# Convolution layer of a four-layer trunk: attention units four steps sooner, half of their projection moved ahead, layer-norm sums of all groups first

## The diff under test

The attention units begin at step 6 in place of step 10, so that the loop has 39 steps in place of 43. The attention's projection of groups 0 and 1 (`opx`) is moved ahead of the layer-norm stage: group 0 into steps 32 to 34, group 1 behind the loop; its two weight blocks are loaded once more for that (`ws_early`). The layer-norm stage squares all groups into `hT`, chunk by chunk, computes the sums of all four groups on TensorE one after the other, and finishes group 0 before the mean and variance of groups 1 to 3; all subtractions of groups 1 to 3 are GpSimd's, four buffers in place of three take their results, and the eviction of a group's projection stands behind the multiplications of the next group. The two remaining groups of `opx` follow the mix projection; norm sums of groups 0 and 1 stand among them, those of groups 2 and 3 among the first up-projections.

```diff
+            W["ws_early", l] = [wview("wout%d" % l, 8, 12, i * 512, (i + 1) * 512) for i in range(2)]
...
-            return at("opx", (l, g, c))
+            return at("opm", (l, 31)) if KINDS[l] == 2 and g < 2 else at("opx", (l, g, c))
...
-    def opx_pe(pe, l, g, o):
-        wi = W["ws", l][o // 4]
-        b = next_bank()
+    def opx_pe(pe, l, g, o, b=None):
+        early = KINDS[l] == 2 and g < 2
+        wi = W["ws_early" if early else "ws", l][o // 4]
+        b = next_bank() if b is None else b
...
-        if o == 0 and g == 0:
+        if o == 0 and g == (2 if KINDS[l] == 2 else 0):
...
     def op_and_mlp_pe(pe, l):
-        for g in range(NG):
+        nm_at = {(2, 6): 0, (3, 4): 1} if KINDS[l] == 2 else {(g, 4): g - 1 for g in range(1, NG)}
+        for g in range(2 if KINDS[l] == 2 else 0, NG):
             for o in range(8):
-                if g > 0 and o == 4:
-                    nm_pe(pe, l, 1, g - 1, next_bank())
+                if (g, o) in nm_at:
+                    nm_pe(pe, l, 1, nm_at[g, o], next_bank())
                 opx_pe(pe, l, g, o)
         for hp in range(4):
             for n, (j, g) in enumerate(up_order(hp)):
                 if hp == 0 and n == 2:
+                    nm_pe(pe, l, 1, 2 if KINDS[l] == 2 else 3, next_bank())
+                if hp == 0 and n == 5 and KINDS[l] == 2:
                     nm_pe(pe, l, 1, 3, next_bank())
...
     def op_and_mlp_act(act, l):
-        for g in range(NG):
+        for g in range(3 if KINDS[l] == 2 else 4):
             nm_sq_act(act, l, 1, g)
             if g > 0:
                 nm_rs_act(act, l, 1, g - 1)
         for hp in range(4):
             for n, (j, g) in enumerate(up_order(hp)):
                 if hp == 0 and n == 1:
+                    nm_rs_act(act, l, 1, 2 if KINDS[l] == 2 else 3)
+                    if KINDS[l] == 2:
+                        nm_sq_act(act, l, 1, 3)
+                if hp == 0 and n == 4 and KINDS[l] == 2:
                     nm_rs_act(act, l, 1, 3)
...
     def op_and_mlp_dve(dve, l):
-        for g in range(NG):
+        lag = 2 if KINDS[l] == 2 else 1
+        for g in range(2 if KINDS[l] == 2 else 0, NG):
             for o in range(8):
                 opx_dve(dve, l, g, o)
-            if g > 0:
-                nm_h_dve(dve, l, 1, g - 1)
-        nm_h_dve(dve, l, 1, 3)
+            if g >= lag:
+                nm_h_dve(dve, l, 1, g - lag)
+        for g in range(NG - lag, NG):
+            nm_h_dve(dve, l, 1, g)
...
-    XA0 = 10
+    XA0 = 6
...
+    OPX_TAIL = {32: (0, 1, 2), 33: (3, 4, 5), 34: (6, 7)}
...
+            for k, o in enumerate(OPX_TAIL.get(n, ())):
+                opx_pe(pe, l, 0, o, (0, 1, 6)[k])
             if n == 0:
                 nm_pe(pe, l, 0, 3, 7)
+        for o in range(8):
+            opx_pe(pe, l, 1, o)
...
+            for o in OPX_TAIL.get(n, ()):
+                opx_dve(dve, l, 0, o)
             if n == 0:
                 nm_h_dve(dve, l, 0, 3)
+        for o in range(8):
+            opx_dve(dve, l, 1, o)
```

More of the change, by code:

```diff
@@ L751, in opx_pe @@
             *up("pe_opx", (l, g, o)))
-        if g == 3 and o % 4 == 3:
+        if g == (1 if early else 3) and o % 4 == 3:
             wl.done(wi, "pe_opx", (l, g, o))
@@ L889, in op_and_mlp_pool @@
         for g in range(NG):
-            load_until(pool, "pe_opx", (l, g, 0))
+            if KINDS[l] == 2 and g < 2:
+                load_until(pool, "pe_opm", (l, 31))
+            else:
+                load_until(pool, "pe_opx", (l, g, 0))
             nm_sq_pool(pool, l, 1, g)
@@ L1781, in cv_sp @@
         channels(7)
[L1785 to L1788, removed]
     LN_ENG = ("D", "P", "D", "A", "D", "P", "D", "A")
     ln_bank = {}
-    def ln_pe(pe, l, g):
-        L = ln_bufs(g)
+    def ln_sq(c, g):
[7 more added lines that the diff above has]
+    def ln_sums_pe(pe, l, g):
         b1, b2 = next_bank(), next_bank()
@@ L1798, in ln_pe @@
         for c in range(8):
-            if g == 0:
-                pe.wait_ge(*at("yl%d" % c, 0))
-        acc(pe, ps[:, b1, :], [(onesb, mt(c, g)) for c in range(8)]).then_inc(*up("pe_lns", g))
+            pe.wait_ge(*at("yl%d" % c, 0))
+            ins = pe.e.matmul(ps[:, b1, :], onesb, mt(c, g), start=c == 0, stop=c == 7)
+        ins.then_inc(*up("pe_lns", g))
         pe.wait_ge(*hold(b2, "lnvar", g))
@@ L1804, in ln_pe @@
             pe.wait_ge(*at("lnsq" + LN_ENG[c], (g, c)))
-            ins = pe.e.matmul(ps[:, b2, :], onesb, L["sq"][c], start=c == 0, stop=c == 7)
+            ins = pe.e.matmul(ps[:, b2, :], onesb, ln_sq(c, g), start=c == 0, stop=c == 7)
         ins.then_inc(*up("pe_lnq", g))
-    def ln_act(act, l, g):
-        L = ln_bufs(g)
-        b1, b2 = ln_bank[g]
+    def ln_sq_act(act, l):
+        act.wait_ge(*at("pe_xP", (l, 15)))
         for c in range(8):
@@ L1813, in ln_act @@
                 act.wait_ge(*at("yl%d" % c, 0))
[L1814 to L1830, removed]
+                for g in range(NG):
+                    act.e.activation(ln_sq(c, g), mt(c, g), AF.Square).then_inc(*up("lnsqA", (g, c)))
+    def ln_sq_dve(dve, l):
+        dve.wait_ge(*at("pe_xP", (l, 15)))
         for c in range(8):
@@ L1833, in ln_dve @@
                 dve.wait_ge(*at("yl%d" % c, 0))
-                if g >= 2:
-                    dve.wait_ge(*at("cvsilu", (l, g - 2, 7)))
-                dve.e.tensor_tensor(L["sq"][c], mt(c, g), mt(c, g), ALU.mult).then_inc(*up("lnsqD", (g, c)))
+                for g in range(NG):
+                    dve.e.tensor_tensor(ln_sq(c, g), mt(c, g), mt(c, g), ALU.mult).then_inc(*up("lnsqD", (g, c)))
+    def ln_sq_pool(pool, l):
+        pool.wait_ge(*at("pe_xP", (l, 15)))
+        for c in range(8):
+            if LN_ENG[c] == "P":
+                pool.wait_ge(*at("yl%d" % c, 0))
+                for g in range(NG):
+                    pool.e.tensor_tensor(ln_sq(c, g), mt(c, g), mt(c, g), ALU.mult).then_inc(*up("lnsqP", (g, c)))
@@ new lines, in ln_rs_act @@
+    def ln_rs_act(act, g):
+        b1, _ = ln_bank[g]
+        act.wait_ge(*at("pe_lns", g))
+        act.e.activation(ln_mu(g), ps[:, b1, :], AF.Copy, scale=1.0 / D).then_inc(*up("lnmu", g))
+        act.wait_ge(*at("lnvar", g))
+        act.e.activation(ln_rs(g), ln_rs(g), AF.Ln, bias=CC(C_EPSL), scale=1.0).then_inc(*up("lnLn", g))
+        act.wait_ge(*at("lnLn", g))
+        act.e.activation(ln_rs(g), ln_rs(g), AF.Exp, scale=-0.5).then_inc(*up("lnrs", g))
+    def ln_var_dve(dve, g):
+        _, b2 = ln_bank[g]
@@ L1837, in ln_dve @@
         dve.wait_ge(*at("lnmu", g))
+        dve.e.tensor_tensor(ln_rs(g), ln_mu(g), ln_mu(g), ALU.mult).then_inc(*up("lnmm", g))
         dve.wait_ge(*at("pe_lnq", g))
-        dve.e.tensor_tensor(L["t"][0], L["mu"], L["mu"], ALU.mult).then_inc(*up("lnmm", g))
         dve.wait_ge(*at("lnmm", g))
-        dve.e.scalar_tensor_tensor(L["t"][0], ps[:, b2, :], 1.0 / D, L["t"][0], ALU.mult, ALU.subtract).then_inc(*up("lnvar", g))
+        dve.e.scalar_tensor_tensor(ln_rs(g), ps[:, b2, :], 1.0 / D, ln_rs(g), ALU.mult, ALU.subtract).then_inc(*up("lnvar", g))
@@ new lines, in ln_silu_act @@
+    def ln_silu_act(act, l, g):
+        for c in range(8):
+            act.wait_ge(*at("lnmul", (g, c)))
+            act.e.activation(mt(c, g), ln_t(8 * g + c), AF.Silu, bias=V("lnb", c), scale=V("lng", c)).then_inc(
+                *up("cvsilu", (l, g, c)))
+    def ln_sub_on_dve(g, c):
[6 more added lines that the diff above has]
+        eng.e.tensor_tensor(ln_t(n), mt(c, g), ln_mu(g), ALU.subtract).then_inc(*up(name, (g, c)))
@@ L1842, in ln_dve @@
+    def ln_norm_dve(dve, l, g):
         dve.wait_ge(*at("lnrs", g))
         for c in range(8):
[L1844 to L1848, removed]
+            t = ln_t(8 * g + c)
+            if ln_sub_on_dve(g, c):
+                ln_sub(dve, l, g, c, "lnsubD")
                 dve.wait_ge(*at("lnsubD", (g, c)))
@@ L1851, in ln_dve @@
                 dve.wait_ge(*at("lnsubP", (g, c)))
-            dve.e.tensor_tensor(t, t, L["rs"], ALU.mult).then_inc(*up("lnmul", (g, c)))
-    def ln_pool(pool, l, g):
-        L = ln_bufs(g)
+            dve.e.tensor_tensor(t, t, ln_rs(g), ALU.mult).then_inc(*up("lnmul", (g, c)))
+    def ln_sub_pool(pool, l, g):
         for c in range(8):
[L1857 to L1866, removed]
+            if not ln_sub_on_dve(g, c):
+                ln_sub(pool, l, g, c, "lnsubP")
@@ L1868, in ln_stage_pe @@
     def ln_stage_pe(pe, l):
-        ln_pe(pe, l, 0)
-        ln_pe(pe, l, 1)
         for g in range(NG):
-            for o in range(8):
[L1873 to L1882, removed]
+            ln_sums_pe(pe, l, g)
+        for u in range(32):
+            opm_pe(pe, l, u, next_bank())
@@ new lines, in ln_stage_act, with ln_stage_dve @@
+    def ln_stage_act(act, l):
[6 more added lines that the diff above has]
+            ln_silu_act(act, l, g)
+    def ln_stage_dve(dve, l):
+        ln_sq_dve(dve, l)
[5 more added lines that the diff above has]
+            ln_norm_dve(dve, l, g)
```

(13 more changed lines are left out.)

## The computation

```python
h = rms_norm(x, norm_mix_g[layer])
proj = h @ c_w_in                     # D = 1024 -> 2*1024 (conv) + 512 (attention queries)
# mix = conformer_conv_mixer(proj[..., :-512])
a, gate = proj[..., :1024], proj[..., 1024:2048]
u = a * sigmoid(gate)                 # GLU
y = causal_depthwise_conv(u, width=31) + conv_b
y = layer_norm(y, ln_g, ln_b)         # over the 1024 channels of each token
mix = silu(y)
xa = memory_cross_attention(proj[..., -512:], memn, ...)   # 4 heads of 128, 256 memory tokens
x = x + concatenate([mix, xa], axis=-1) @ w_out            # (1024 + 512) -> 1024
h2 = rms_norm(x, norm_mlp_g[layer])
x = x + square(relu(h2 @ w_up)) @ w_down
```

## Where the time went without the edit

| | before |
|---|---|
| time, median of 3 runs | 3715.47 us (3712.14 to 3718.13) |
| time of the profiled execution | 3717.82 us |
| span of its slowest core (the profile) | 3716.2 us |
| TensorE busy | 3362.5 us, 90% of the span |
| ScalarE, VectorE, GpSimd busy | 49%, 41%, 18% |
| TensorE busy from 2000 to 2100 us | 92.52 of 100 us, granted clock 1.00 |
| TensorE busy from 2100 to 2200 us | 59.33 of 100 us, granted clock 0.78 |
| TensorE busy from 2200 to 2300 us | 85.69 of 100 us, granted clock 0.92 |
| TensorE busy from 2300 to 2400 us | 99.47 of 100 us, granted clock 1.00 |

### One profiled run, no edit

How to read it: one execution, slowest core, us unless ns; L and a number is a source line. 1 busy time by engine, 2 the same in 40 slices (tenths; PEclk the granted TensorE clock), 3 DMA queues, 4 the chain that set the end, 5 groups by cost and what they waited for, 6 DMA issues and landing times.

```text
span 3716.2 us, 54406 instructions; the slowest of 8 cores (3700.2 to 3716.2 us)
## 1 busy us (share of the span) xinstructions
PE 3362.5 (90%) x18587; PEld 1639.8 (44%) x18920; DVE 1521.4 (41%) x2411; ACT 1822.1 (49%) x2912; POOL 663.1 (18%) x883
## 2 busy tenths in 40 slices
PE   3789889999989889999999769999997778899999
PEld 1456534444444434444445324444444444344444
DVE  3656634222466534221155476221165664431222
ACT  3667556223547565224447644234447665554222
POOL 2445401000022101000010031000024442010000
PEclk8888999999999999999999979999999999999999
DMA  6131222433220021443234403342311122132333
GB/s 136 18 46 24 30 35 35 56 47 40 41 29 13 13 26 32 57 54 38 35 69 117 90 1 46 48 61 35 40 23 24 24 27 32 23 40 35 40 40 102
DMA packets 259882, 160.05 MB, mean 43 GB/s; under 512 B 4768, under 2 KB 248736, under 8 KB 259616
## 3 DMA queue, kind: packets, MB, share of 16 engines
q0 software_dynamic: 225888, 116.24, 25.2%
q1 hardware_dynamic: 33728, 40.31, 3.5%
HBM read 255.98 MB, written 16.78 MB: 73 GB/s over the span
## 4 chain that ended last, share of the span: by engine, by line
PE 74%; ACT 9%; DVE 8%; issue 5%; POOL 2%; DMA 1%; ACTq 0%; DVEq 0%; another core or an unknown queue 0%; SPq 0%; POOLq 0%
PE ps L429 72%; DVE hT L496 2%; POOL mixT L1285 1%; DVE scr L1256 1%; ACT mixT L1144 1%; DVE mixT L1251 1%; ACT mixT L1142 1%; ACT mixT L1151 1%; DVE xT L760 1%; PE ps L1414 1%; ACT mixT L1160 1%; DVE mixT L692 1%; ACT scr L670 1%; ACT scr L673 1%; ACT mixT L1127 1%
## 5 line engine op out<-in xcount | busy, mean ns | idle before, releaser
L429 PE MATMUL ps<-hT,wslot 128*128 128x512 bf16 x6762 | 1561.4, 385 | 97.9 <-DVE mixT L692 36.9
L429 PE MATMUL ps<-mixT,wslot 128*128 128x512 bf16 (+1 forms) x4544 | 1063.0, 381 | 38.2 <-DVE xT L760 11.5
L429 PEld LDWEIGHTS ps<-hT,wslot 128*128 128x128 bf16 x6944 | 678.6, 99 | 900.4 <-issue 178.0
L820 DVE TENSOR_TENSOR xT<-ps,xT 128x512 f32<-128x512 f32 x512 | 351.9, 691 | 1189.9 <-PE ps L429 1189.9
L801 ACT ACTIVATE scr<-ps 128x512 f32<-128x512 f32 x512 | 304.9, 595 | 865.0 <-PE ps L429 862.8
L429 PEld LDWEIGHTS ps<-mixT,wslot 128*128 128x128 bf16 x4640 | 455.1, 98 | 586.1 <-issue 53.6
L429 PE MATMUL ps<-scr,wslot 128*128 128x512 bf16 (+1 forms) x1099 | 271.2, 370 | 1.2
L803 ACT ACTIVATE mixT<-scr 128x512 bf16<-128x512 f32 x384 | 242.1, 630 | 36.2 <-ACT scr L801 1.1
L416 POOL DMA_DIRECT2D wslot<-wdn x64 | 56.2, 878 | 733.6 <-PE ps L429 733.6
L416 POOL DMA_DIRECT2D wslot<-wup x64 | 56.4, 881 | 622.1 <-PE ps L429 604.7
L429 PE MATMUL ps<-scr,cstb 128*128 128x512 bf16 x443 | 139.6, 386 | 27.1 <-ACT scr L1514 8.5
(11 more groups left out here) (162 smaller groups left out, 3353.0 us busy)
## 6 DMA issues: line engine op xcount, KB each, us to landing
wslot<-wup POOLq DMA_DIRECT2D x64, 512.0 KB, 6.1
wslot<-wdn POOLq DMA_DIRECT2D x64, 512.0 KB, 5.7
wslot<-win POOLq DMA_DIRECT2D x53, 512.0 KB, 5.9
wslot<-wout POOLq DMA_DIRECT2D x24, 512.0 KB, 5.6
xT<-x SPq DMA_DIRECT2D x8, 1024.0 KB, 24.7
wslot<-wkv POOLq DMA_DIRECT2D x16, 512.0 KB, 6.2
y<-xT SPq DMA_DIRECT2D x6, 1024.0 KB, 4.2
ud<-scr SPq DMA_DIRECT2D x8, 512.0 KB, 6.4
```

What stands on the lines that cost most here:

```text
L429: ins = pe.e.matmul(out, a, b, start=i == 0, stop=i == len(pairs) - 1)
L820: dve.e.tensor_tensor(xT[:, o, gs(g)], ps[:, mlp_bank["dn", l, hp, o, g], :], xT[:, o, gs(g)], ALU.add).then_inc(*up("dnadd", (l, hp, o, g)))
```

## Expected

In the convolution layer, groups running almost in series, not TensorE, were the limit; later groups would be set by VectorE and GpSimd. Up-projections 43 us earlier, less 2 us for norm sums, gave about 41 us: 3674 us, range 3658 to 3694.

## Timing with the edit

New time over old: 0.9935, so faster.

The changed kernel takes 3693.03 us (median of three runs, 3690.23 to 3693.70) against 3716.8 us for the kernel before: ratio 0.9935, 95% interval 0.9915 to 0.9954, that is 24 us less. All figures here are of undisturbed runs, since some executions of a program on all eight cores are lengthened by a lower clock on one die; with one such run counted in, the median is 3693.36 us.

A forecast was written before the change was run, and what follows sets the result against it.

The forecast's parts named there:

- the sooner attention: Convolution layer's loop: two attention units move from the idle tail into the full loop, about 6 us; tail loses as much or more.
- The stage itself: Layer-norm stage: other groups' statistics 12 us, second group's normalising 10 us, later groups some 17 us each; mix projection ends near 2221.
- The step that failed: Before the norm: sixteen of 32 attention-projection units fill waits; the first group's projection starts about when it did, near 2150.
- The moved half of the projection: Behind the mix projection: 64 matmuls, 14 us, leave the path; the remaining half with its norm takes another 20 us.
- The start of the up-projections: First up-projections: start near 2241 instead of 2284.34; two norm sums put behind their start cost 2 us more.
- The slower case that the forecast named: Norm stage: GpSimd and VectorE slow each other, 29 us a group; statistics add 12, tail 15; about 3728 us; slower 0.03.

## Looking back

### Why the prediction was right in direction and its gain too large

The kernel became faster because the layer-norm stage of the convolution layer no longer runs its groups in series. From the first group's statistics (ScalarE's logarithm of its variance) to the last addition of the mix projection it took 112.2 us before and 85.9 us after. The new stage alone, with the attention as it was, took 24.2 us off the kernel's end, against 25.1 us for the whole change (here and below medians over the cores of a profiled execution, counted from the layer's first gate, the start of ScalarE's first exponential in it) and 24 us by the measured times.

The forecast was 41 us: the first up-projection 43 us earlier, less 2 us behind its start. It came 30.8 us earlier (355.5 against 386.3), and 5.7 us were lost behind its start. The time of 3693 us lies inside the stated range of 3658 to 3694 by 1 us; that it does is luck, since two losses of 11 and 9 us in the loop's tail had not been seen, and only the sooner attention, which won 11 us there where about nothing was counted, made up for one of them.

- The stage itself was forecast well. It was said that statistics of three groups cost 12 us, the second group's normalising 10 us, and later groups come every 17 us, by VectorE's evictions and multiplies and GpSimd's subtractions. Measured on the slowest core: 12.3 us (2155.35 to 2167.61, ScalarE), then 10.7 us until the last Silu of the second group (2178.32), then groups 17.7 and 16.7 us apart. From the mix projection's end to the first up-projection 20 us were forecast and 21 measured from its last addition.
- The step that failed was that the moved half of the attention's projection fills waits before the norm, and that with two attention units moved into the loop the first group's projection begins about when it did. It began 6.2 us later (260.0 against 253.8). With the new stage alone it began 3.6 us earlier (250.2), with the sooner attention another 10.6 us earlier (239.6, squares held back as below), with half of the projection moved ahead 11.3 us later again (250.9), and 9.1 us later still (260.0) by a collision that the forecast did not see. With the attention ended sooner, GpSimd's eight squares, now of all groups at once, start while VectorE still has a weight tile of the convolution to make. That multiply took 9.0 us instead of 0.82 on every core, and the loop's last two steps waited for it. With GpSimd's squares held back until the tile was made, it took 0.82 us, the kernel ended 10.0 us earlier and its profiled execution took 3679.61 us. With the attention begun at step 10 the hold-up was absent; with the old stage's two squares it was 2.2 us.
- The moved half of the projection, 64 matmuls, was counted as 14 us taken off the path. It was worth nothing: with the squares held back in both, the kernel ended 1782.9 us after the first gate with that half ahead and 1783.1 us with it behind. It saves 17.5 us behind the mix projection. But its matmuls and additions stand in front of the statistics, which begin 11.4 us later for it, and 5.5 us are lost after it, where two norm sums and a weight load now stand among the up-projections.
- The start of the up-projections was mis-sized: 2 us were counted for two norm sums put there, and 6.5 us were lost after the last addition of the attention's projection. Up to 3.6 us of it, by core, was a wait for the fourth weight block, whose load GpSimd issued only after squares that wait for TensorE. With the squares held back and the load put before GpSimd's last squares no core waited for it, and the end came 1.5 us earlier (3.4 us by the whole spans of three runs each). What the two norm sums cost by themselves no run shows.

Taken one after the other, the parts are: the new stage alone -24.2 us; attention four steps sooner, with the squares held back, another -10.7 us (1793.8 to 1783.1); half of the projection ahead -0.2 us; the hold-up by GpSimd +10.0 us; in all -25.1 us. In another order a part can weigh otherwise: with the hold-up there, moving half of the projection ahead cost 2.4 us (1790.5 to 1792.9).

The slower case that the forecast named, GpSimd and VectorE slowing each other until a group takes 29 us, did not come. They did slow each other, four VectorE multiplies taking 6.28 us beside GpSimd's subtractions and 2.48 us without, but a group took 17.7 us. The same pair of engines took back 10 us at another place, in the loop's tail.

### What to carry to other kernels

Work that fills an engine's idle time is only free if nothing on the critical path comes behind it in that engine's order: the moved projection filled TensorE and VectorE just ahead of the statistics that everything waited for. When work on GpSimd is gathered into one block and started sooner, look at what VectorE does in exactly that stretch: eight squares in a row made one multiply of 0.82 us take 9.0 us here. Price a change of several parts by its parts, since two of them can meet and take back a part of the gain: here the new stage's squares met the sooner end of the attention, and 10 us went.

### What the runs showed of the hardware

A VectorE multiply with both inputs in SBUF did not finish until GpSimd had run eight squares from SBUF back to back: 9.0 us beside eight squares of 8.01 us, 3.03 us beside two squares of 2.04 us, 0.82 us with none. It did not get a turn between two of these squares. That is not so of every row of GpSimd instructions: beside the subtractions of the normalising, VectorE's multiplies of SBUF operands took 1.57 us each (four in 6.28 us) and 0.62 us without them (four in 2.48 us), so each waited for about one subtraction and not for the row. Why the squares left no turn and the subtractions did, no run shows. With the squares held back until the weight tiles were made, a VectorE multiply of PSUM and SBUF stood beside the same squares and took 0.69 us, no longer than elsewhere.

The Trainium skill, "SBUF — State Buffer", section "Who interferes with whom", says that a VectorE instruction with two SBUF inputs contends with a GpSimd instruction that reads SBUF, and that one with at most one SBUF input, outside the two-port modes, does not. The traces agree with both: 9.0 us against 0.82, and 0.69 beside the squares. The Trainium skill's section "SBUF: two separate sides" on the same page also has it that whichever starts first keeps the ports for its whole instruction while the other is blocked. The multiplies beside the subtractions fit that. The one beside the squares does not by its records: it started 0.3 us before the first square (2110.3 against 2110.60), was still the one blocked, and waited for all eight GpSimd instructions and not for one.
